# Loading each 1 MB weight piece of a decoder layer by two transfers of 512 KB

## The diff under test

The weights lie in DRAM as (piece, half, 128 rows, 4 KB) in place of (piece, 128 rows, 8 KB). Each piece is loaded by two transfers, one for each half of the slot's columns, and both add 16 to the slot's semaphore. TensorE's wait counts them: `landed(n)` adds up 32 for each piece of weights and 16 for each piece of sub-keys that the slot has held up to piece n. Sub-keys, gathers and all else stay.

```diff
+SUBS = [FIRST_PIECE[f"sub{i}"] for i in range(STAGES)]
+def landed(n):
+    return 16 * sum(1 if m in SUBS else 2 for m in range(n % SLOTS, n + 1, SLOTS))
...
             def load(n):
                 if n >= SLOTS:
                     sp.wait_ge(w_used, n - SLOTS + 1)
-                if n in subs:
-                    sp.dma_start(ring[:, n % SLOTS, 0:D], subkeys[subs.index(n)]).then_inc(w_here[n % SLOTS], 16)
+                if n in SUBS:
+                    sp.dma_start(ring[:, n % SLOTS, 0:D], subkeys[SUBS.index(n)]).then_inc(w_here[n % SLOTS], 16)
                 else:
-                    sp.dma_start(ring[:, n % SLOTS], weights[n]).then_inc(w_here[n % SLOTS], 16)
+                    for h in range(2):
+                        sp.dma_start(ring[:, n % SLOTS, h * D:(h + 1) * D], weights[n, h]).then_inc(w_here[n % SLOTS], 16)
...
             def piece(name, i):
                 n = FIRST_PIECE[name] + i
-                pe.wait_ge(w_here[n % SLOTS], 16 * (n // SLOTS + 1))
+                pe.wait_ge(w_here[n % SLOTS], landed(n))
                 return ring[:, n % SLOTS]
...
-    weights = np.concatenate([laid[n] for n, _, _ in STREAM], axis=1).reshape(P, PIECES, SLOT).transpose(1, 0, 2)
+    weights = np.concatenate([laid[n] for n, _, _ in STREAM], axis=1).reshape(P, PIECES, 2, D).transpose(1, 2, 0, 3)
```

More of the change, by code:

```diff
@@ L235, in _ @@
             sp.dma_start(x_sb[:, 4:KD], xT[1]).then_inc(S("x_here1"), 16)
-            subs = [FIRST_PIECE[f"sub{i}"] for i in range(STAGES)]
             def load(n):
```

## The program it belongs to

```python
def reference(x, mem, ...):                       # x (1, 256, 1024), mem (1, 256, 1024), float32
    h = rmsnorm(x, ln_mix)
    hq, hf, hi, hg, mq, mk, mv, ga, gb = split(h @ w_in)        # w_in 1024 x 5632
    z = sigmoid(ga) * (hgrn2(hq, hf, hi, hg) @ w_up_a) + sigmoid(gb) * (moba(mq, mk, mv) @ w_up_b)
    x = x + z @ w_out
    x = x + cross_attn(rmsnorm(x, ln_cross), rmsnorm(mem, ln_mem), wq, wk, wv, wo)   # each 1024 x 1024
    x = x + peer(rmsnorm(x, ln_ffn), peer_query, sub_keys, expert_u, expert_v)
    return rmsnorm(x, ln_final)

def peer(h, ...):                                 # 8 heads, 16 of 128 x 128 experts for each token and head
    scores of both halves of the query against 128 keys each; top 16 of the 256 sums of the two top 16
    act = gelu(<h, expert_u[e]>);  y = sum over heads and experts of softmax weight * act * expert_v[e]
```

## The kernel as it stood

| what | before |
|---|---|
| device time, median of 3 executions | 295.4 us (294.79 to 297.19) |
| span of the profiled execution, slowest core (core 4) | 291.8 us (cores: 288.7 to 291.8) |
| that execution's own device time | not listed apart from the three above |
| PE busy | 185.2 us (63%) |
| DVE busy | 114.7 us (39%) |
| moved by DMA | 94.21 MB in 14165 packets, mean 323 GB/s |

### Its profile

One profiled execution on the slowest core, in us unless ns is written; L12 is line 12 of the kernel. 1 busy time (PEld: TensorE's weight loads), 2 busy tenths in 40 slices (PEclk: granted clock), 3 DMA queues, 4 the chain that ended last, 5 costly groups with the idle time before them and its releaser, 6 DMA issues.

```text
span 291.8 us, 3897 instructions; the slowest of 8 cores (288.7 to 291.8 us)
## 1 busy us (share of the span) xinstructions
PE 185.2 (63%) x1616; PEld 98.7 (34%) x1616; DVE 114.7 (39%) x274; ACT 41.9 (14%) x111; POOL 47.7 (16%) x55
## 2 busy tenths in 40 slices
PE   1499999499999968567687468530562423323334
PEld 0388887254564534103573216110110000000001
DVE  1900689125043131001110007578965454345362
ACT  2200313010126111010101011102110000000003
POOL 2441010000000000000000002771474434400000
PEclk9999999859999999755889757655555555555557
DMA  7999999999999999999999999999999999999980
GB/s 170 308 348 300 357 335 334 337 345 352 344 314 330 338 343 348 329 331 347 337 350 334 333 325 321 334 336 349 336 318 341 347 350 339 349 317 340 342 284 24
DMA packets 14165, 94.21 MB, mean 323 GB/s; under 512 B 1775, under 2 KB 2168, under 8 KB 3268
## 3 DMA queue, kind: packets, MB, share of 16 engines
q1 hardware_dynamic: 8784, 60.00, 61.5%
q0 software_dynamic: 5216, 33.89, 34.3%
q10 hardware_dynamic: 148, 0.08, 0.1%
HBM read 93.76 MB, written 0.20 MB: 322 GB/s over the span
## 4 chain that ended last, share of the span: by engine, by line
DMA 58%; PE 24%; SPq 6%; DVE 6%; issue 3%; ACT 1%; POOL 1%; DVEq 0%
DMA ring<-in_weights 24%; DMA ring<-in_experts,arena 23%; PE bank L314 20%; DMA ring<-in_subkeys 12%; SPq L244 5%; PE bank L564 1%; POOL ring L281 1%; DVE arena L942 1%; SPq L247 1%; DVE arena L875 1%; PE bank L418 1%; PE bank L507 1%; PE bank L466 1%; DVE arena L872 1%; ACT arena L605 0%
## 5 line engine op out<-in xcount | busy, mean ns | idle before, releaser
L314 PE MATMUL bank<-ring,arena 128*32 128x256 f32 (+3 forms) x704 | 68.7, 418 | 13.0 <-DMA ring<-in_weights 7.9
L564 PE MATMUL bank<-ring,arena 128*32 128x256 f32 x256 | 34.5, 634 | 60.7 <-DVE arena L936 60.7
L281 POOL DMA_INDIRECT ring<-in_experts,arena x34 | 37.8, 1113 | 171.9 <-DVE arena L919 137.6
L942 DVE SCALAR_TENSOR_TENSOR arena<-ring,arena 128x1024 f32<-128x1024 f32 x32 | 39.2, 1226 | 36.4 <-DMA ring<-in_experts,arena 36.2
L314 PEld LDWEIGHTS bank<-ring,arena 128*32 128x32 f32 (+1 forms) x704 | 32.8, 127 | 44.4 <-issue 23.4
L564 PEld LDWEIGHTS bank<-ring,arena 128*32 128x32 f32 x256 | 6.5, 141 | 88.5 <-DVE arena L936 88.5
L314 PE MATMUL bank<-arena,ring 128*128 128x256 f32 x128 | 31.1, 408 | 3.9 <-DMA ring<-in_weights 3.9
L314 PEld LDWEIGHTS bank<-arena,ring 128*128 128x128 f32 x128 | 26.3, 207 | 9.1 <-issue 5.0
L314 PE MATMUL bank<-ring,xg 128*32 128x256 f32 x192 | 16.8, 487 | 10.7 <-DMA ring<-in_weights 10.7
L711 ACT ACTIVATE arena<-arena 128x1 f32<-128x1 f32 x32 | 6.5, 203 | 74.5 <-DVE arena L942 74.5
L314 PEld LDWEIGHTS bank<-ring,xg 128*32 128x32 f32 x192 | 6.2, 130 | 19.1 <-DMA ring<-in_weights 14.6
(11 more groups left out here) (177 smaller groups left out, 153.3 us busy)
## 6 DMA issues: line engine op xcount, KB each, us to landing
ring<-in_weights SPq DMA_DIRECT2D x54, 1024.0 KB, 32.7
x_sb<-in_xT SPq DMA_DIRECT2D x2, 512.0 KB, 5.9
mem_sb<-in_mem SPq DMA_DIRECT2D x1, 1024.0 KB, 36.4
ring<-in_subkeys SPq DMA_DIRECT2D x2, 512.0 KB, 32.7
ring<-in_experts,arena POOLq DMA_INDIRECT x34, 31.8
arena<-past_rows POOLq DMA_DIRECT2D x4, 56.0 KB, 7.7
out<-arena SPq DMA_DIRECT2D x1, 128.0 KB, 1.7
pack<-in_packed SPq DMA_DIRECT2D x1, 93.5 KB, 2.6
```

Of the source, the lines that this page charges most:

```text
L281: pool.indirect_dma_start(dst, None, table, bass.IndirectOffsetOnAxis(ap=index.bitcast(u32), axis=0)).then_inc(here, 16)
L314: return nc.tensor.matmul(o, lhsT, rhs, start=start, stop=stop)
L564: last = nc.tensor.matmul(y[j * OWN:(j + 1) * OWN, 0:T].rearrange("p (b c) -> p b c", c=P), l["cd"][:, n % 4, :], v[:, j], start=False, st ...
L942: STT(out=l["junk"], in0=ring[:, slot(n), 0:D], scalar=1.0, in1=l["H"], op0=ALU.mult, op1=ALU.mult, accum_out=l["dots"][:, n:n + 1]).then_ ...
```

## Measured

New time over old: 1.0119, so slower.

| what | before | after |
|---|---|---|
| device time, median of 4 executions | 295.6 us (294.79 to 297.19) | 299.17 us (298.02 to 300.60) |
| ratio, 95% interval | | 1.0119 (1.0083 to 1.0156) |
| that of the profiled execution | | 299.4 us |
| span of the slowest core | 291.8 us (cores 288.7 to 291.8) | 297.5 us (cores 294.1 to 297.5) |
| DMA packets | 14165 | 21943 |

What follows compares the result with a forecast made beforehand. The prediction took the rate of incoming data on full DMA engines as the bound. It took 1 us for the added packets, nothing for issues, and predicted 296.3 us, range 293.0 to 301.0.

Steps and rivals of the forecast that it cites:

- the 1 us that was taken: Weight queue: of 0 to 5 us for 486 more packets an engine, 1 us, most hiding behind a rate set by bytes.
- That the DMA engines bound the kernel: All 16 DMA engines: busy with a share of 1.00 at 338 GB/s from 29 to 100 us, so data rate sets the end.
- That no bytes are added, but 7,776 packets, 486 an engine: Weight queue: 54 more transfers of 144 packets each, 7,776 on top of 8,784, with no bytes moved.
- That a packet costs 0 to 10 ns beside its bytes, 0 to 5 us in all: DMA engines: 486 more packets on each engine at 0 to 10 ns would be 0 to 5 us.
- the last gathers, mostly of 4 KB packets, as 3% slower: End of the gathers: 4 KB rows at 318 GB/s and a share of 0.97, 3% under 338 at full share.
- That the gather queue has more packets for a MB and takes no more time: Two big queues: weights took 47.9 us a MB at 146 packets, gathers 47.3 us at 154.
- That the issue side is free: SyncE's weight loads: pieces land 32.7 us after issue, SyncE is ten pieces ahead, so twice as many issues delay nothing.
- That the engines stay full where weights and gathers meet: Where weights and gathers share the engines: weights may land later, but the total stays and the engines stay full.
- The prediction also let the weights land later: Where weights and gathers share the engines: smaller weight packets may lose share to the gathers and land later.
- The strongest way to the other side: Weight queue: unhidden cost for each 4 KB packet, 307 GB/s, 184 us in place of 168, kernel about 312 us.

## Review

### Why the prediction held in its range and missed in two steps

Forecast was a small loss, 296.3 us in a range of 293.0 to 301.0; measured were 299.17 us against 295.6. The time lies in the range, but the loss of 3.6 us is over three times the 1 us that was taken, and slower by over 1%, which came, had been given a chance of 0.28, against 0.57 for within 1%. The main cause of the measured outcome: cutting the same bytes into 4 KB packets in place of 8 KB gives each DMA engine 432 more packets of data, each with a fixed time of about 9 ns by the packets' medians (8 ns by their means) of which hardly anything is hidden, and the engines were full to begin with. With one transfer for each piece, as before, but 4 KB packets, the kernel took 299.38 us (ratio 1.0122 against the change's 1.0119); with 2 KB packets 306.69 us (1.0382). With 4 KB packets out of the old DRAM layout it took 304.13 us, so the new layout isn't the cause. Over all cores the engines were busy for 3.9 us more and empty for 1.0 us more, in a span that was 4.9 us longer in the mean.

- That the DMA engines bound the kernel: right. The share stayed at 1.00 through the weight phase, and the 3.9 us more of busy time are most of the longer span.
- That no bytes are added, but 7,776 packets, 486 an engine: right, to the packet (16560 against 8784).
- That a packet costs 0 to 10 ns beside its bytes, 0 to 5 us in all: the bound held (9 ns by the packets' median times: 309 ns for 8 KB, 159 ns for 4 KB). **The term that was mis-sized is the 1 us taken out of it, on the ground that most should hide behind a rate set by bytes.** Hardly anything hid: the weight queue held each engine of the slowest core 179.5 us before and 183.3 us after, and in the mean over the cores 178.3 and 181.9 us, 3.6 us more. The mean packets say how. An 8 KB packet took 386 ns in the mean, 77 ns over its median, so the engines did wait for something besides; but two 4 KB packets took 2 x 197 = 394 ns, 8 ns more. The wait and the fixed time add up. The prediction had a hint of the size in hand: it read the last gathers, mostly of 4 KB packets, as 3% slower at full share than the weight phase, which over the 168 us of weights would be an estimate of 5 us. The weight phase came out 2% slower (333 or 334 GB/s, not 339 to 342).
- That the gather queue has more packets for a MB and takes no more time: true as read, but no measure of a packet's cost. The two queues' packets were of nearly one size (8 KB), and the 8 packets for a MB between them are mostly semaphores' and small ones; at 9 ns they are 0.07 us in 47, far below what else sets the two queues apart. The medians of two sizes in one queue would have told it: even before, 4 KB packets of other transfers took 159 ns.
- That the issue side is free: right for the time, though the landing time fell from 32.7 to 18.2 us, which wasn't foreseen. With 8 KB packets and no more than 6 MB in flight (18.9 us to landing) the kernel took 295.34 us, ratio 1.0012.
- **That the engines stay full where weights and gathers meet: wrong on half of the cores.** The choice of experts comes after the last piece of the first query, and that came later; the first gathers were issued at 184.7 us in the mean, not 179.6, and cores 0, 1, 3 and 5 had a DMA share of 0.49 to 0.71 from 184 to 188 us. On core 1 the empty time is (1 - 0.49) x 4 + (1 - 0.70) x 4 = 3.2 us. Over all cores the hole is small: from 176 to 200 us an engine was empty for 1.1 us in the mean, not 0.4, which is 0.7 us of the 4.9 us by which the mean span grew. The same hole is there with one transfer of 4 KB packets (1.3 us), so it belongs to the packets as well. The weights' longer engine time, 3.6 us, would account for most of the 5.1 us by which the first gathers came later; what made up the rest is open. The prediction also let the weights land later, but because gathers take share from them; they came late while no gather was there yet.
- The strongest way to the other side, 312 us by a rate of 307 GB/s with 4 KB packets, did not come. 307 GB/s is what 8 KB packets moved from 8 to 12 us, when the kernel starts; at 4 KB the weight phase ran at 333.

The Trainium skill, in "DMA: Bandwidth & Descriptors", section "Why small descriptors are slow (HBM only)", states a fixed overhead of about 3 cycles for each packet inside the engine, besides descriptor metadata, and shows it on 256 bytes. In kind the trace agrees; in size it measured about 9 ns a packet, seen at 8, 4 and 2 KB, and the measured number is what gives this kernel's loss.

The Trainium skill, in "DMA: Bandwidth & Descriptors", section "Rules for kernel authors", advises 1 MB or more for each transfer. Here the transfer's size alone made no difference that shows: with 4 KB packets, transfers of 1 MB and of 512 KB took 299.38 and 299.17 us.

### What to carry to other kernels

Where the DMA engines are full, count the packets for each engine, not the transfers: this kernel paid 7 to 9 ns for each, so prefer the longer contiguous row; of 2, 4 and 8 KB, 8 KB was the best, and longer ones were not tried. Read the fixed cost from the times of two packet sizes in the trace, and don't discount it because the engines seem held up by something else. If a load must be cut in two by columns, lay both halves as blocks in DRAM: the same two transfers out of strided rows took 304.13 us and not 299.17. And look where one stream hands over to the next: where the last pieces of a stream start the choice of what is loaded next, the engines can run empty when these come late. That was 0.7 us in the changed kernel, and 4.7 us with the strided rows.

### What the runs showed of the hardware

- The time of a packet on the weight queue was a median of 309 ns for 8 KB, 159 ns for 4 KB, 84 ns for 2 KB and 9 ns for a semaphore's: 9 ns and 75 ns for each 2 KB fits all four.
- How much is in flight depends on the packets: a piece landed after 32.7 us with one transfer of 8 KB packets, 23.2 us with one of 4 KB, 18.2 us (each half) with two of 4 KB, 17.8 us with one of 2 KB. The queue holds fewer bytes of small packets: at the weight phase's rates these are about 11 MB, 7.7, 6.1 and 5.7 MB (estimates from landing time and rate). The first is a lower bound for the queue, as SyncE also waited for free slots there. Neither a fixed number of packets nor of transfers fits the other three. Limiting it to 6 MB cost nothing (295.34 us).
- A core moved up to 425 GB/s while its neighbour moved less than usual. Core 2 of the changed kernel:

```profile
188.00:192.00 4.00, 2.67 (x12) 0.67 (x13) 1.45 (x6) 0.00 (x0) 2.91 (x4) 0.68 1.02 425
```

and core 3:

```profile
188.00:192.00 4.00, 2.11 (x28) 0.57 (x20) 3.52 (x14) 0.00 (x0) 3.11 (x4) 0.81 0.90 297
```

Core 3 had a share of 0.70 and 203 GB/s in the 4 us before. Together the two rows are 722 GB/s, against 340 on each in the weight phase before; each core's time counts from its own first instruction, so that the two stretches coincide is assumed. By the Trainium skill, "HBM Reference", section "Specifications (TRN2)", two cores share one memory of about 716 GB/s, and one that streams alone gets about 425; the trace agrees with the first number, at 722 GB/s. The second was reached here too (425 GB/s), though core 2 wasn't alone: core 3 still moved 297. That a shared memory holds the engines back (the 77 ns between mean and median) fits this, but it isn't shown, as no run here took the neighbour away.
